# Moving one gate's computation ahead of an output projection, and one norm block from GpSimd to VectorE

**Trace summary.** One profiled execution on the slowest core, in us unless ns is written; L12 is line 12 of the kernel. 1 busy time (PEld: TensorE's weight loads), 2 busy tenths in 40 slices (PEclk: granted clock), 3 DMA queues, 4 the chain that ended last, 5 costly groups with the idle time before them and its releaser, 6 DMA issues.

```text
span 1003.9 us, 12099 instructions
## 1 busy us (share of the span) xinstructions
PE 923.7 (92%) x4171; PEld 453.4 (45%) x4171; DVE 462.3 (46%) x1051; ACT 228.0 (23%) x469; POOL 108.8 (11%) x163
## 2 busy tenths in 40 slices
PE   2799999999999999999996998989889999999992
PEld 0355445645544444444442466534544444444441
DVE  1166724334525444435453274735443543543547
ACT  2223223212211111211113114311211212111112
POOL 2300011200110000000002201020211000000002
PEclk9899999999899999999998999899999999999996
DMA  9992242775899999999999474320759999999961
GB/s 304 362 379 88 75 180 95 276 274 205 337 419 418 420 420 421 419 422 419 421 360 358 111 280 176 128 91 21 250 191 417 417 422 419 420 420 419 420 274 63
DMA packets 76393, 301.52 MB, mean 300 GB/s; under 512 B 9562, under 2 KB 9914, under 8 KB 51017
## 3 DMA queue, kind: packets, MB, share of 16 engines
q1 hardware_dynamic: 67224, 280.76, 71.1%
q0 software_dynamic: 8000, 16.14, 4.8%
q10 hardware_dynamic: 1136, 4.19, 1.1%
HBM read 307.68 MB, written 5.31 MB: 312 GB/s over the span
## 4 chain that ended last, share of the span: by engine, by line
PE 79%; DMA 10%; DVE 4%; ACT 3%; SPq 1%; issue 1%; POOLq 0%; DVEq 0%; POOL 0%; ACTq 0%
PE psum L1122 19%; PE psum L775 17%; PE psum L1149 9%; DMA ring<-in_w_exp_up 7%; PE psum L857 4%; PE psum L983 4%; PE psum L1107 4%; PE psum L1108 3%; PE psum L795 3%; PE psum L1084 3%; DMA ring<-in_w_mod 2%; DMA arena<-h_rows,arena 2%; PE psum L1256 1%; PE psum L1061 1%; PE psum L881 1%
## 5 line engine op out<-in xcount | busy, mean ns | idle before, releaser
L1122 PE MATMUL psum<-ring,arena 128*64 128x512 f32 x1024 | 227.2, 596 | 4.8 <-DMA ring<-in_w_exp_up 2.4
L775 PE MATMUL psum<-ring,ht 128*128 128x512 f32 (+1 forms) x432 | 171.3, 553 | 6.7 <-DVE ht L1670 4.4
L1122 PEld LDWEIGHTS psum<-ring,arena 128*64 128x64 f32 x1024 | 73.9, 138 | 153.2 <-issue 153.2
L775 PEld LDWEIGHTS psum<-ring,ht 128*128 128x128 f32 x432 | 81.6, 192 | 88.4 <-issue 79.5
L1149 PE MATMUL psum<-ring,arena 128*64 128x512 f32 x512 | 116.9, 599 | 1.0 <-DVE arena L2045 1.0
L1998 DVE TENSOR_TENSOR ht<-ht,psum 128x512 f32<-128x512 f32 x172 | 105.5, 682 | 6.5 <-PE psum L1108 5.4
L2041 DVE TENSOR_TENSOR arena<-arena,psum 128x256 f32<-128x256 f32 x32 | 13.5, 422 | 167.1 <-ACT arena L1526 167.1
L1533 ACT ACTIVATE y_top<-psum,arena 128x512 fp32r<-128x512 f32 x64 | 44.0, 687 | 174.2 <-PE psum L1149 174.2
L1107 PE MATMUL psum<-y_top,to_token 128*128 128x512 f32 x192 | 79.3, 413 | 3.8 <-DVE y_low L2029 3.8
L2029 DVE SCALAR_TENSOR_TENSOR y_low<-psum,arena,y_top 128x512 fp32r<-128x512 f32 x64 | 48.1, 751 | 69.5 <-ACT y_top L1533 69.5
L1108 PE MATMUL psum<-y_low,to_token 128*128 128x512 f32 x192 | 76.7, 399 | 0.0
(11 more groups left out here) (334 smaller groups left out, 895.9 us busy)
## 6 DMA issues: line engine op xcount, KB each, us to landing
ring<-in_w_exp_gate SPq DMA_DIRECT2D x32, 2048.0 KB, 15.9
ring<-in_w_exp_up SPq DMA_DIRECT2D x32, 2048.0 KB, 19.9
ring<-in_w_exp_down SPq DMA_DIRECT2D x32, 2048.0 KB, 18.5
ring<-in_w_mod SPq DMA_DIRECT2D x24, 2048.0 KB, 15.9
ring<-in_w_in_even SPq DMA_DIRECT2D x5, 2048.0 KB, 19.9
ring<-in_w_in_odd SPq DMA_DIRECT2D x3, 2048.0 KB, 21.6
ring<-in_w_out_even SPq DMA_DIRECT2D x2, 2048.0 KB, 8.6
shift_scale<-mod_rows POOLq DMA_DIRECT2D x2, 2048.0 KB, 9.0
```

The lines of the kernel that those rows point to most:

```text
L775: mm = pe.matmul(psum[:, to, 0:cols], HT[:, b, k, :], w[:, k, :], start=(k == 0), stop=(k == KC - 1))
L1122: mm = pe.matmul(psum[64 * e:64 * e + 64, 2, :], XT[:, k, 64 * e:64 * e + 64], RG[:, gate:gate + 2, e, k, :], start=(k == 0), stop=(k == K ...
```

**Starting point.**

- median of 3 runs: 1009.51 us (1004.51 to 1013.52)
- profiled execution: 1005.7 us, span 1003.9 us
- TensorE (PE) busy: 923.7 us, 92% of the span
- VectorE (DVE) busy: 462.3 us, 46%
- ScalarE (ACT) busy: 228.0 us, 23%
- GpSimd (POOL) busy: 108.8 us, 11%
- HBM, read and written: 312 GB/s over the span
- chain that ended last: PE 79%, DMA 10%, DVE 4%, ACT 3%

**Reference program.**

```python
for l in range(2):
    m = split(silu(c) @ w_mod[l] + b_mod[l], 6)          # six rows for each of two streams
    h = rms_norm(x, norm1_g[l]) * (1 + m[1]) + m[0]
    x = x + m[2] * mixer_l(h)                            # even mixer, then attention
    h = rms_norm(x, norm2_g[l]) * (1 + m[4]) + m[3]
    x = x + m[5] * hier_moe(h, ...)                      # m[5]: the layer's closing gate
y = rms_norm(x, final_norm_g)
```

**Patch.** The gate `norm_1` comes ahead of `even_out` in the order of the weights; its products run on TensorE before the spatial gating, its sum before the even output projection, and its row is stored before the expert stage begins. In the second layer, the last norm block is computed on VectorE in two parts, the gain before its wait for the counts and the shift after `first_hot`; ScalarE stores it. `first_rows` waits for the last block of `H` only before the matmul that reads it.

```diff
-MOD_BANKS = {..., "norm_1": (5, 3), ...
+MOD_BANKS = {..., "norm_1": (5, 6), ...
-    first += of("gate") + of("scale") + [("even_out", n) for n in range(2)] + of("norm_1") + of("router") + of("places")
+    first += of("gate") + of("scale") + of("norm_1") + [("even_out", n) for n in range(2)] + of("router") + of("places")
...
@@ gpsimd
             load_router(0)
+            store_rest("norm_1")
...
                     load(turned_bias_rows[16:24, :], d["norm1_g"][1].rearrange("(r c) -> r c", c=P), "turned_bias_in")
-                    store_rest("norm_1")
...
                 if l == 1:
-                    pool.wait_ge(S("row_scaled"), 2)
-                    pool.wait_ge(S("rows_in"), 16 * 2)
-                    pool.tensor_tensor(H[:, 2, :], H[:, 2, :], GS[:, 1, 1, :], ALU.mult).then_inc(S("pool_steps"), 1)
-                    pool.wait_ge(S("pool_steps"), 4)
-                    pool.tensor_tensor(H[:, 2, :], H[:, 2, :], GS[:, 0, 1, :], ALU.add).then_inc(S("h_ready"), 2)
-                    pool.wait_ge(S("h_ready"), 2 * NB * 4)
-                    pool.dma_start(h_rows[1][2 * P:3 * P, :], H[:, 2, :]).then_inc(S("stored"), 16)
                     store_rest("norm_3")
-                pool.wait_ge(S("h_stored"), 16 * (NB + 2 * l))
-                if l == 1:
-                    pool.wait_ge(S("stored"), 16 * 7)
+                pool.wait_ge(S("h_stored"), 16 * NB * (l + 1))
...
@@ tensor
             pe.wait_ge(S("u_ready"), 4)
+            mod_products(mods("norm_1")[0])
             pe.wait_ge(S("decay_small"), 16 * 11)
...
+            mod_sum(mods("norm_1")[0])
             w = [chunk("even_out", n) for n in range(2)]
             pe.wait_ge(S("ob_ready"), 1)
             out_part(0, False)
+            pe.wait_ge(S("rest_row_ready"), mods("norm_1")[0] - FRONT + 1)
             out_part(1, False)
...
                     turn_for_router(1, 1)
-                    mod_products(mods("norm_1")[0])
                     logits(1)
                     turn_for_router(1, 2)
                     logits(2).then_inc(S("routing_ps"), 1)
-                    mod_sum(mods("norm_1")[0])
                     mod_products(mods("router")[0])
...
                         if n == 0:
                             pe.wait_ge(S("routing_sb"), 7 * l + 2 + b)
+                        if b == NB - 1:
+                            pe.wait_ge(S("h_ready"), 2 * NB * (u + 1) - 1 + n)
...
-                if l == 0:
-                    pe.wait_ge(S("rest_row_ready"), mods("norm_1")[0] - FRONT + 1)
-                else:
+                if l == 1:
                     mod_sum(mods("norm_3")[0])
-                pe.wait_ge(S("h_ready"), 2 * NB * (u + 1))
...
@@ scalar
                 inverse_root(f"gla_{b}", gla_ms[:, 4 * b:4 * b + 4], gla_rs[:, 4 * b:4 * b + 4])
+            mod_copies(mods("norm_1"))
...
-                    mod_part_copy(mods("norm_1")[0])
                     ht_block(u, 2, both=False)
                     store_rows(2)
-                    mod_row_copy(mods("norm_1")[0])
...
                     ht_part(2, 1)
-                    act.wait_ge(S("row_scaled"), 1)
-                    act.activation(H[:, 2, :], X[:, 2, :], ACT.Copy, scale=rs[:, 2:3]).then_inc(S("row_scaled"), 1)
...
                     mod_copies(mods("norm_3"))
+                    store_rows(2)
...
@@ vector
-                    norm_root(3, 2, S("row_scaled"))
+                    norm_root(3, 2)
...
+                def last_block(part):
+                    for n in range(2):
+                        cols = slice(n * 512, (n + 1) * 512)
+                        if part == "gain":
+                            a = dve.scalar_tensor_tensor(H[:, 2, cols], X[:, 2, cols], rs[:, 2:3], GS[:, 1, 1, cols], ALU.mult, ALU.mult)
+                        else:
+                            dve.tensor_tensor(H[:, 2, cols], H[:, 2, cols], GS[:, 0, 1, cols], ALU.add).then_inc(S("h_ready"), 1)
+                    if part == "gain":
+                        link(a)
+
+                if l == 1:
+                    dve.wait_ge(S("rows_in"), 16 * 2)
+                    last_block("gain")
+
                 dve.wait_ge(S("routing_ps"), 5 * l + 2)
...
                     dve.scalar_tensor_tensor(first_hot[:, b, :], ...).then_inc(S("routing_sb"), 1)
+                if l == 1:
+                    last_block("shift")
                 link(dve.tensor_tensor(in_first, across(2), along(slot_c, 2), ALU.is_equal))
```

More of the change, by code:

```diff
@@ L114 @@
 FRONT = len(MOD_GROUPS["front"])
-MOD_BANKS = {"even": (4, 4), "gate": (0, 1), "scale": (2, 3), "norm_1": (5, 3), "router": (2, 3), "places": (4, 3), "norm_2": (2, 3),
+MOD_BANKS = {"even": (4, 4), "gate": (0, 1), "scale": (2, 3), "norm_1": (5, 6), "router": (2, 3), "places": (4, 3), "norm_2": (2, 3),
              "attention": (2, 3), "norm_3": (2, 3)}
@@ L534, in _ @@
                     sp.dma_start(dst[:, cols], H[:, b, cols]).then_inc(S("h_stored"), 16)
-            sp.wait_ge(S("h_stored"), 16 * (2 * NB - 1) + 16 * 2 * NB)
+            sp.wait_ge(S("h_stored"), 16 * NB * 2 + 16 * 2 * NB)
         @block.gpsimd
@@ L1615, in link, with inverse_root @@
                 dve.wait_ge(S("dve_links"), links[0])
-            def inverse_root(tag, v, y, t, ready=None):
+            def inverse_root(tag, v, y, t):
                 dve.wait_ge(S("roots"), ROOTS.index(tag) + 1)
@@ L1622, in inverse_root, with norm_root @@
                 link(dve.tensor_tensor(t, t, v, ALU.mult))
[L1623 to L1630, removed]
+                link(dve.scalar_tensor_tensor(y, t, 1.5, y, ALU.add, ALU.mult))
+            def norm_root(u, b):
                 dve.wait_ge(S("squares"), NB * u + b + 1)
@@ L1634, in norm_root @@
                 dve.scalar_tensor_tensor(mean, ss[:, 2 * b:2 * b + 1], EPS, ss[:, 2 * b + 1:2 * b + 2], ALU.add, ALU.add).then_inc(S("mean_squares"), 1)
-                inverse_root(f"norm_{u}_{b}", mean, root, rt[:, b:b + 1], ready)
+                inverse_root(f"norm_{u}_{b}", mean, root, rt[:, b:b + 1])
             def norm_block(u, b):
```

**Predicted.** TensorE was taken to bound both changed stretches (busy 92% of the span), the expert loops alternating between its pace and the weight stream's. 1009.5 - 1.7 (first layer) - 2.9 (second layer) gave about 1005 us, between 997 and 1011.

**Effect.** Change in run time: +0.38%.

| | before | changed |
|---|---|---|
| median of 19 runs | 1007.45 us (1004.32 to 1013.57) | 1012.25 us (1004.30 to 1021.14) |
| ratio, 95% interval | | 1.0038 [1.0020, 1.0056] |
| profiled execution | 1005.7 us, span 1003.9 us | 1014.2 us, span 1012.4 us |
| TensorE busy | 923.7 us | 928.7 us |
| VectorE, GpSimd busy | 462.3, 108.8 us | 461.4, 103.3 us |

The kernel became slower by 0.38%, some 3.8 us, where about 4.5 us less were forecast. The two profiled executions lie 8.5 us apart, more than the medians: that of before lies under its median, that of after above. The ratio compares fast runs alone, which leaves out the changed kernel's longest run (1021.14 us), and it is not the quotient of the two medians, which lie 0.48% apart.

The account below looks back on a forecast made before the run.

Parts of the forecast that it names:

- about 5.9 us are added there: First layer, ahead of the even output projection: gate products (3.64 us), sum (1.87 us) and a bias step lengthen gapless TensorE work.
- About 4.6 us come back in the routing: First layer's routing: moving the gate out returns about 2.4 us for its sum and 2.2 us for its products.
- A fuller ring gives back about 3 us: First layer's expert loop, second half: expert loads starting some 5 to 15 us sooner save about 3 us.
- Second layer: about -2.9 us: Second layer's routing: 3.7 us of TensorE waiting on slowed VectorE steps go; the gain on VectorE costs 0.8 us.
- The rival named in the forecast: First layer's 5.9 us not recovered, TensorE waiting in routing as its clock falls; last block's later store delays gather; about 1013 us.

**Why the prediction was wrong.**

**Main cause.** The change makes the kernel 0.38% slower (1.0038 [1.0020, 1.0056]) because it puts the gate's two weight chunks ahead of the weights of the even output projection, and TensorE then waits for the latter: 8.0 us of idle time ahead of the projection in the profile, and 2.8 us more in the projection, whose first 16 matmuls ran at a lower granted clock (9.64 us against 7.03). With the first-layer part of the change alone the wait was there again (8.0 us) and the kernel took 1.0046 [1.0022, 1.0071] of the time before. With GpSimd's 3 MB of row broadcasts held until those weights had landed, and all else as changed, the wait was gone and the kernel took 1005.7 us, 0.9963 [0.9942, 0.9984] of the time before.

**The step that failed: "about 5.9 us are added there".** The forecast charged the stretch ahead of the projection with the gate's work, 5.9 us, and with nothing else. The work was priced rightly: 3.7 to 3.8 us of products and about 2 us of sum. What the sum lacked is a term for the weights, 10.8 us by the profile. The forecast looked at what the new order of loads frees (the gate's slots, so that expert weights start sooner) and not at what it puts back: two chunks moved ahead push the projection's two behind them, and the loads of this queue landed in the order of their issue (192.3, 199.2 and 211.5 us). Before, the second half of the projection's weights landed 8.1 us after its issue; after, it was the third of three transfers and took 28.1 us, and with the row broadcasts held 21.0 us. So of the 20 us, 12.9 come from the place in the queue, which used up the 6 us by which the weights had been early, and 7.1 from the broadcasts of the gate row and of the shift and scale rows in the same stretch. From 190 to 211.5 us the DMA engines were full and moved 396 GB/s; as an estimate from that rate, each 1024 KB beside the weights cost them some 2.6 us (1.05 MB over 396 GB/s). Holding the broadcasts did not make the order harmless: in one of the two profiles with them held, 1.3 us of the wait were left.

The page "DMA: Bandwidth & Descriptors" of the Trainium skill, in the section "Issuing engines are not separate DMA queues", says that DMAs begun by ScalarE, SyncE or GpSimd run on the same 16 DMA engines and interleave. The runs agree: a load issued by SyncE got 7.1 us shorter when only GpSimd's loads were issued later.

**"About 4.6 us come back in the routing."** This was too much. Of the gate's work taken out of the first layer's routing, 2.9 us came back (35.4 to 32.5), as with the first-layer part alone (32.4), but none in the profile with only the broadcasts held (35.5). With the products gone TensorE stands for 0.8 us ahead of the logits of block 1. The granted clock in the stretch was 0.84 in the changed kernel and 0.76 with the broadcasts held, against 0.90 before; at 0.76 the router gate's products took 6.40 us instead of 3.98. That the new gap made the clock fall was not tried.

With the broadcasts held, the kernel (0.9963) is no faster than the kernel with the second-layer part alone (0.9956), so the moved gate gains nothing that these runs can show even without the long wait. Of these two profiles, the first took 14.6 us in the stretch ahead of the projection and the second 9.2, so 5.4 us were added; the routing took 35.5 and 35.6 us, and the expert loop, 239.8 against 244.7 us, gave back 4.9.

**"A fuller ring gives back about 3 us" in the first layer's expert loop.** The mechanism was right and the size a little low: 4.5 us (244.3 to 239.8). With the row broadcasts held, and the expert loads too, so that the second of them started 14 us ahead of the loop as before the change, the loop took 243.9 us again.

**"Second layer: about -2.9 us".** This held: 2.7 us (21.9 to 19.1) in that routing, and the second-layer part alone took 0.9956 [0.9932, 0.9980] of the time. Before the change, while GpSimd multiplied the last norm block and then added to it, two VectorE steps of 0.17 and 0.26 us took 1.96 and 2.16 us, and ended when GpSimd's did (721.19 against 721.15 us, 723.79 against 723.67). GpSimd's second step, and a VectorE step beside it:

```profile
721.30 2.37 POOL L662 TENSOR_TENSOR h<-h,shift_scale 128x1024 f32<-128x1024 f32 x1
...
721.43 0.17 DVE L1904 TENSOR_REDUCE arena<-arena 128x3 f32<-128x12 f32 x1
```

The page "SBUF — State Buffer" of the Trainium skill, section "SBUF: two separate sides", calls the port pair that VectorE and GpSimd share an exclusive lock for a whole instruction, which a VectorE step with two SBUF inputs needs against a GpSimd step that reads SBUF. The trace agrees: a reduction with one input, issued at 721.43 while GpSimd's second step ran (721.30 to 723.67), took its usual 0.17 us.

**The rival named in the forecast** (the added 5.9 us are not recovered because TensorE waits in the routing and its clock falls, and the gather is delayed; about 1013 us) came near the time by luck. Its first term was there in part: at most 2.9 us came back in the routing. Its second was not: with the second-layer part alone, the time from the second layer's first expert matmuls to the end was 263.4 us, against 263.3 before. The largest loss, the wait for the projection's weights, was in neither: with the broadcasts held all of the added work is still there, and the kernel takes 0.75% less time than the changed one.

**What to carry to other kernels.**

When work moves ahead and takes its weights with it, write down for each transfer behind it the new landing time: its place in the queue, plus all bytes that other engines load in the same stretch, over the rate that the trace shows there. A wait that the profile calls "issue" can be a DMA: look up what the program waits for at that line, and compare the landing times. Before taking such a change back, try the cheap repair: hold the loads that are not urgent until the urgent one has landed. Then measure the repaired part against leaving it out: here the repair gave back 0.75%, and the moved gate was still worth nothing measurable (0.9963 with it, 0.9956 without it).

**What the runs showed of the hardware that was not expected.**

The granted clock of TensorE fell in the spatial gating, a stretch without idle time, in some executions and not in others. In the profile before the change that stretch took 6.4 us at a clock of 1.00. In the one with the second-layer part alone, which has the same work there, it took 9.2 us at a clock of 0.67 (190.67 to 199.83): its matmuls nearly doubled in length from 193.8 us on (groups of 2.04 to 2.08 us instead of 1.12 to 1.16). So 2.8 us of the difference between these two profiles are of this kind. That this is a reason why the profiled executions of the case differ by more than the ratios is likely, but was not tried.
